# State-space groups: which engine makes the weighed tokens, the decay tables and the rests of weight chunks

## What was changed

GpSimd gets a program of its own for the groups: it makes s_spot (`table`), xdt and xe (`weighed`), and the rests of the weight chunks sbc of groups 1 to 7 and sx of groups 2 to 7. VectorE's program loses these instructions, and with them its waits for the copied tokens. The products on TensorE that read xdt wait for a new semaphore (s_xdt). An unused semaphore is dropped.

```diff
+              or x[0] == "sbc" and x[1] > 0 or x[0] == "sx" and x[1] > 1]   # rests made by GpSimd
...
+            def ssd_groups():                          # GpSimd
+                def table(nx):
+                    sg, st = nx // 4, nx % 4
+                    if nx:
+                        pool.wait_ge(s.r_in, R_IN + 2 * nx)
...
+                    g.do(pool.tensor_tensor(s_spot..., s_rows... , head_of..., ALU.mult), s.r_tbl)
+                def weighed(dst, weights, sg, st, d):
...
+                    return pool.tensor_tensor(dst[d], x, w.unsqueeze(2).to_broadcast([P, SR, SP_]), ALU.mult)
+                def step(sg, st):
+                    nx, ns = 4 * sg + st - 2, 5 * sg + st
+                    if st >= 2:
+                        for d in range(2):
+                            if nx:
+                                pool.wait_ge(s.s_y, 2 * (nx - 1) + d + 1)
+                            g.do(weighed(s_xdt, s_dt, sg, st, d), s.s_xdt)
+                        if nx + 1 < 4 * SG:
+                            table(nx + 1)
+                    if st < 5:
+                        for d in range(2):
+                            if ns:
+                                pool.wait_ge(s.s_st, 2 * (ns - 1) + d + 1)
+                            g.do(weighed(s_xe, s_te, sg, st, d), s.s_xend)
+                pool.wait_ge(s.gp_rows, 2)
+                table(0)
+                pool.wait_ge(s.gp_rows, 3)
+                for sg in range(SG):
+                    pool.wait_ge(s.str_out, NT * sg + 2)
+                    step(sg, 0)
+                    step(sg, 1)
+                    pool.wait_ge(s.str_out, NT * (sg + 1))
+                    for st in range(2, 6):
+                        step(sg, st)
+                        if st == 2 and sg + 1 < SG:
+                            chunk_rest(("sbc", sg + 1))
+                    if sg + 2 < SG:
+                        chunk_rest(("sx", sg + 2))
...
                 for d in range(2):                     # TensorE, ssd_outputs
+                    pe.wait_ge(s.s_xdt, 2 * nx + d + 1)
                     pe.wait_ge(s.r_w, R_IN + 2 * nx + d + 1)
...
                 if st >= 2:                            # VectorE, ssd_step
                     for d in range(2):
-                        v.do(dve.tensor_tensor(s_xdt[d], xt[d], over(s_dt[:, tile[d], hs[d]]), ALU.mult))
...
-                if st >= 2:
-                    ssd_spread(nx + 1)
-                if st < 5:
-                    for d in range(2):
-                        v.do(dve.tensor_tensor(s_xe[d], xt[d], over(s_te[:, tile[d], hs[d]]), ALU.mult), s.s_xend)
...
-                    dve.wait_ge(s.str_out, NT * g + 2)  # VectorE, ssd_groups
-                    dve.wait_ge(s.str_out, NT * (g + 1))
-                        if g + 1 < SG and st == 2:
-                            chunk_rest(("sbc", g + 1))
-                    if g + 2 < SG:
-                        chunk_rest(("sx", g + 2))
```

More of the change, by code:

```diff
@@ L210 @@
 FIRST_GIN = [("gin", PARTS[0], hg, 0) for hg in range(GH // HG)]
-POOL_RESTS = [x for x in SPLITS if x in FIRST_GIN or x[0] == "gz" or x[0] == "gout" and x[2] == 0]
+POOL_RESTS = [x for x in SPLITS if x in FIRST_GIN or x[0] == "gz" or x[0] == "gout" and x[2] == 0
+              or x[0] == "sbc" and x[1] > 0 or x[0] == "sx" and x[1] > 1]
 VEC_RESTS = [x for x in SPLITS if x not in POOL_RESTS]
@@ L338, in __init__ @@
         self.str_out = new("str_out")
+        self.s_xdt = new("s_xdt")
         self.s_xend = new("s_xend")
@@ L372, in __init__ @@
         self.s5_yd = new("s5_yd")
-        self.s5_gelu = new("s5_gelu")
         self.s5_u = new("s5_u")
@@ L1150, in rest_tokens @@
                              s.ht_copied if first + count == 4 else None)
+            def ssd_groups():
[3 more added lines that the diff above has]
+                        pool.wait_ge(s.r_in, R_IN + 2 * nx)
+                    heads = slice(SR * sg, SR * sg + SR)
+                    g.do(pool.tensor_tensor(s_spot.rearrange("p (r i) -> p r i", r=SR),
+                                               s_rows[:, st * P:(st + 1) * P].bitcast(F32).unsqueeze(1).to_broadcast([P, SR, P]),
+                                               head_of[:, heads].unsqueeze(2).to_broadcast([P, SR, P]), ALU.mult), s.r_tbl)
+                def weighed(dst, weights, sg, st, d):
+                    t = CHUNK_OF[d][st]
+                    x = s_xtok[sg % 2][:, t, :].rearrange("p (r c) -> p r c", r=SR)
+                    w = weights[:, t, 32 * d + SR * sg:32 * d + SR * sg + SR]
+                    return pool.tensor_tensor(dst[d], x, w.unsqueeze(2).to_broadcast([P, SR, SP_]), ALU.mult)
[27 more added lines that the diff above has]
+                        chunk_rest(("sx", sg + 2))
@@ L1152, in _ @@
             slot_numbers(0)
             rest_tokens(0)
+            ssd_groups()
             slot_numbers(1)
@@ L2977, in mix @@
                     act.wait_ge(s.s5_yd, t + 1)
-                    a.do(act.activation(yg[:, t, :], yg[:, t, :], ACT.Gelu_apprx_tanh), s.s5_gelu)
+                    a.do(act.activation(yg[:, t, :], yg[:, t, :], ACT.Gelu_apprx_tanh))
                     a.settle()
@@ L3605, in ssd_scalars @@
                 dve.wait_ge(s.tl_rows, 3)
-                v.do(dve.scalar_tensor_tensor(out=s_rows, in0=s_rows0.bitcast(F32), scalar=rest_rows, in1=ps[:, 1, :], op0=ALU.mult, op1=ALU.add))
+                v.do(dve.scalar_tensor_tensor(out=s_rows, in0=s_rows0.bitcast(F32), scalar=rest_rows, in1=ps[:, 1, :], op0=ALU.mult, op1=ALU.add), s.gp_rows)
                 dve.wait_ge(s.tl_act, 5)
-                v.do(dve.tensor_tensor(s_te, s_te, s_dt, ALU.mult))
+                v.do(dve.tensor_tensor(s_te, s_te, s_dt, ALU.mult), s.gp_rows)
                 for p in s_pre:
@@ L3612, in ssd_scalars @@
                 v.settle()
[L3614 to L3622, removed]
             def ssd_conv(g, i):
@@ L3648, in ssd_step @@
                 nx, ns = 4 * g + st - 2, 5 * g + st
-                xt = [s_xtok[g % 2][:, t, :].rearrange("p (r c) -> p r c", r=SR) for t in tile]
                 if st >= 2:
                     for d in range(2):
-                        v.do(dve.tensor_tensor(s_xdt[d], xt[d], over(s_dt[:, tile[d], hs[d]]), ALU.mult))
                         dve.wait_ge(s.r_in, R_IN + 2 * nx + d + 1)
@@ L3687, in ssd_groups @@
                     ssd_conv(0, i)
-                    if i == 2:
-                        v.settle()
-                        ssd_spread(0)
                 ssd_own(0)
```

## The computation

```python
# xs: tokens x heads x 64, dt: tokens x heads, B, C: tokens x 128, cum: running sum of dt*A
G  = C @ B.T                                     # 128 x 128, shared by the 4 heads
W  = G * exp(cum[:, None] - cum[None, :]) * tril # one table for each head
y  = W @ (xs * dt)                               # "xdt", the weighed tokens of the output
y += (C * exp(cum)) @ h                          # the state that comes in
h  = h * exp(total) + B.T @ (xs * dt * exp(total - cum))   # "xe", the weighed tokens of the state
```

## Baseline

| | |
|---|---|
| median of 3 runs | 3885.51 us (3883.05 to 3891.35) |
| span of the profiled execution | 3882.4 us |
| busy in the span | PE 3618.2 us (93%), DVE 1831.5 (47%), ACT 978.9 (25%), POOL 413.7 (11%) |
| the eight groups | 1622.6 to 2074 us of the span |
| 1740 to 1796 us (56 us) | PE busy 53.26, DVE 47.75, ACT 35.34, POOL 0; granted clock 1.00 |
| 2020 to 2075 us (55 us, last group) | PE busy 38.58, DVE 44.17, ACT 27.18, POOL 0; granted clock 0.75 |

### One profiled run, no edit

One profiled execution on the slowest core, in us unless ns is written; L12 is line 12 of the kernel. 1 busy time (PEld: TensorE's weight loads), 2 busy tenths in 40 slices (PEclk: granted clock), 3 DMA queues, 4 the chain that ended last, 5 costly groups with the idle time before them and its releaser, 6 DMA issues.

```text
span 3882.4 us, 52846 instructions
## 1 busy us (share of the span) xinstructions
PE 3618.2 (93%) x22292; PEld 2363.9 (61%) x22292; DVE 1831.5 (47%) x2974; ACT 978.9 (25%) x1881; POOL 413.7 (11%) x937
## 2 busy tenths in 40 slices
PE   7999999999999998999989988888898999999999
PEld 5788778876344444877766763222244443477887
DVE  4665356642121223588885540110146467845443
ACT  4522242233111112465664121000024300221000
POOL 1133013301000000000000000000040047300000
PEclk9999999998999999899998989999997999999999
DMA  5332323132989885221111428999922012232331
GB/s 212 117 94 65 120 96 98 49 131 109 378 336 384 333 336 213 82 88 55 55 44 46 133 105 350 420 421 421 403 81 66 22 46 65 73 120 66 109 108 55
DMA packets 277563, 631.42 MB, mean 163 GB/s; under 512 B 62544, under 2 KB 204368, under 8 KB 218448
## 3 DMA queue, kind: packets, MB, share of 16 engines
q1 hardware_dynamic: 274704, 627.40, 44.0%
q10 hardware_dynamic: 2624, 0.66, 0.1%
HBM read 611.75 MB, written 16.25 MB: 162 GB/s over the span
## 4 chain that ended last, share of the span: by engine, by line
PE 73%; DVE 12%; DMA 10%; ACT 4%; issue 2%; SPq 0%; DVEq 0%; ACTq 0%
PE ps L1760 11%; PE ps L2042 11%; PE ps L1766 4%; DMA arena<-moe_w_down 4%; PE ps L1333 4%; PE ps L1338 4%; PE ps L1329 4%; PE ps L2105 4%; DMA arena<-moe_w_up 2%; PE ps L2282 2%; DMA arena<-moe_w_gate 2%; PE ps L1667 2%; PE ps L1850 1%; DVE arena L3801 1%; ACT arena L2781 1%
## 5 line engine op out<-in xcount | busy, mean ns | idle before, releaser
L1760 PE MATMUL ps<-arena 128*64 128x512 f32 x3072 | 706.2, 599 | 74.4 <-DMA arena<-moe_w_down 24.1
L1760 PEld LDWEIGHTS ps<-arena 128*64 128x64 f32 x3072 | 206.0, 136 | 522.8 <-issue 375.8
L1329 PE MATMUL ps<-h_second,w_rest 128*128 128x512 f32 (+1 forms) x1088 | 360.3, 348 | 1.8 <-DVE h_second L3100 1.5
L3517 DVE SCALAR_TENSOR_TENSOR arena<-arena,ps 128x512 f32<-128x512 f32 (+1 forms) x48 | 30.2, 656 | 555.4 <-PE ps L1760 555.4
L1329 PEld LDWEIGHTS ps<-h_second,w_rest 128*128 128x128 f32 x1088 | 206.6, 190 | 29.0 <-DVE h_second L3100 3.7
L1333 PE MATMUL ps<-h_first,w_rest 128*128 128x512 f32 (+1 forms) x576 | 205.3, 372 | 0.6 <-DVE arena L3675 0.5
L2712 ACT ACTIVATE m_yx_lead<-ps 64x512 fp32r<-64x512 f32 x64 | 37.8, 591 | 613.5 <-PE ps L1760 612.7
L3525 DVE TENSOR_TENSOR m_yx_rest<-ps,m_yx_lead 64x512 fp32r<-64x512 f32 x64 | 44.1, 688 | 297.1 <-ACT m_yx_lead L2712 296.1
L3801 DVE TENSOR_TENSOR arena<-arena,ps 128x512 f32<-128x512 f32 x86 | 58.4, 687 | 266.1 <-ACT arena L3014 140.1
L1766 PE MATMUL ps<-arena 128*32 128x256 f32 x3072 | 175.7, 381 | 0.0
L2105 PE MATMUL ps<-arena 128*128 128x512 f32 x384 | 168.5, 595 | 0.7 <-ACT arena L2936 0.7
(11 more groups left out here) (575 smaller groups left out, 7276.9 us busy)
## 6 DMA issues: line engine op xcount, KB each, us to landing
arena<-moe_w_gate SPq DMA_DIRECT2D x128, 1024.0 KB, 8.8
arena<-moe_w_up SPq DMA_DIRECT2D x128, 1024.0 KB, 9.6
arena<-moe_w_down SPq DMA_DIRECT2D x128, 1024.0 KB, 11.7
arena<-ada_w SPq DMA_DIRECT2D x48, 1024.0 KB, 6.8
arena<-ffn_w_gate_up SPq DMA_DIRECT2D x22, 1024.0 KB, 5.1
arena<-gdn_w_in SPq DMA_DIRECT2D x16, 1024.0 KB, 9.1
arena<-w_in SPq DMA_DIRECT2D x28, 512.0 KB, 4.0
arena<-ssd_w_x SPq DMA_DIRECT2D x8, 1024.0 KB, 4.9
```

Source lines behind the costliest of these rows:

```text
L1329: rests = lambda k: pe.matmul(out, wh[:, k, cols_], hT_lo[k][:, x], start=False, stop=(tail_from is not None and k == KD - 1))
L1760: mm = pe.matmul(ps[CAPX * h:CAPX * h + CAPX, bank, :], x[:, 0:CAPX], w[:, 512 * h:512 * h + 512], **flags)
```

## A guess before measuring

TensorE was taken to bound the eight groups, so work off VectorE counts only where it ends a TensorE wait. Terms of 9 + 3 + 2 = 14 us less gave 3872 us, range 3861 to 3882.

## On the chip

Change in run time: +1.6%.

The changed kernel takes 3948.34 us (median of 4 runs, 3944.80 to 3956.92) beside 3885.07 us before: the ratio is 1.0163, with a 95% interval of 1.0150 to 1.0175, or 63 us slower. Its profiled execution has a span of 3943.0 us, 60.6 us over that of before.

What follows compares the result with a forecast made beforehand.

Steps and rivals of the forecast that it cites:

- 2.4 us to spare behind the sbc rest: Tightest place: rest of sbc ends at 1759.3, both xdt at 1760.8, TensorE wants them at 1763.2; 2.4 us to spare.
- The strongest way to a slower kernel: GpSimd's spread-operand operations take twice as long or slow VectorE's; xdt 2 to 3 us late in seven groups; 3893 us; slower 0.07.
- the 723 that were assumed: GpSimd was taken to need 723 ns where VectorE took 419, slower but keeping up.
- the wait for the decay product: TensorE's 10.6 us, nearly all in the last group: VectorE's xdt before the mask comes off, 0.7 us in four steps, 3 us.
- The sum of 14 us: Gain over the whole stretch from three waits of TensorE: 9 + 3 + 2 us.
- the wait for xe: TensorE's 9.5 us at each group's second state product: GpSimd makes xe once the old one is read; about 9 us back.
- The wait for the state update: TensorE's 9.0 us of waits for VectorE's state update were to stay, that chain being untouched.
- the wait for tokens: VectorE's convolution starts some 0.6 us earlier before the waits for transposes of the last three groups: 2 us.

## Afterwards

### Why the prediction was wrong

**The main cause.** The 13 rests of weight chunks (128x2048, 4.5 to 4.8 us each) that GpSimd makes hold up VectorE. Each of them held one VectorE instruction with two SBUF inputs, issued while it ran, until it had ended itself: a state update of 0.42 us took 4.6, the last tap of a convolution, 1.02 us, took 5.2. TensorE waits for the first directly (33.4 us in all, 9.0 before) and for the second through ScalarE's silu and the transposes (26.0 us, 5.3 before). With the rests alone put back on VectorE the kernel took 3876.1 us instead of 3948.3; with the rests alone moved, and nothing else, it took 3965.6 instead of 3885.6. So the rests cost 72 to 80 us, and everything else in the change gains 9.5 (3876.1 beside 3885.6).

**That it is a lock and not slowness or lateness** is shown by a kernel with each rest cut into four instructions: same engine, same order, more time on GpSimd in sum (6.0 us for a rest instead of 4.68), and 52 us came back (3896.4 us), as VectorE got in between the pieces after less than 1 us. Instructions with an input in PSUM kept their 684 and 420 ns throughout, one of them in the midst of a rest that held the next instruction for 4.26 us. This is the rule of the Trainium skill, "SBUF — State Buffer", section "Who interferes with whom": a VectorE instruction with two SBUF inputs contends with a GpSimd instruction that reads SBUF, because "its second input comes through the shared read interface", and what they contend for is "an exclusive lock". The traces agree: 4.58 us for the update that was issued 0.2 us behind a rest of 4.50. The lock has two sides in them: where such a VectorE instruction was issued at the same moment as a rest of the changed kernel or before it, the rest took 4.8 us instead of 4.5.

**The slow clock makes the waits dearer.** Of the 66 us that seven groups lose, 39 are idle time and 27 are the same products run slower: the granted clock is 0.92 over the stretch instead of 1.00. Behind a wait of 4.7 us for the state update it stood at 0.50 for 5.6 us. With the rests back it is 1.00 and the 27 us are gone (TensorE is busy 382.0 us, 380.5 before).

**The step that failed.** The forecast took GpSimd's and VectorE's instructions as independent, each with the duration that it has alone, and asked only whether GpSimd would be done in time; it found 2.4 us to spare behind the sbc rest. That was true and beside the point: GpSimd's results were hardly ever waited for (3.8 us in all, 0.5 at most). What GpSimd's instruction does to VectorE while it runs was left out of the sum. Each rest took 2.28 us of work off VectorE and made it stand still for 3.8 to 4.2 us instead, in front of an instruction that TensorE waits for. So 14 us less became 63 us more.

**The strongest way to a slower kernel** named contention between the two engines, VectorE's operations made slower among it, at 3893 us and with a chance of 0.07. It put it in the wrong place and far too small: it looked for GpSimd's operations with spread operands as the cause and for xdt 2 to 3 us late in each group, and not for the rests. TensorE's waits list none for xdt. GpSimd's 128x256 products did take 756 ns in the mean (616 median), close to the 723 that were assumed, and did little harm: they hold VectorE up for no more than their own length, 905 ns instead of 684 for the Ce product, and with the rests back the wait for the decay product behind it is 11.0 us, 10.6 before.

**The sum of 14 us was near, its terms less so**, with the rests back on VectorE. Of the wait for xe, 9.5 us, about 9 were to go; 5.9 went (3.6 us left, for GpSimd). The wait for the state update was to stay at 9.0 and fell to 4.3. Of the wait for the decay product about 3 us were to go, in the last group; there it stayed (10.0 before, 10.2 with the rests back), and the last group became 3.1 us shorter all the same (41.4 us instead of 44.5), mostly because its wait for xe fell from 2.4 to 0.2 us. So that term came out by luck. Of the wait for tokens 2 us were to go and 1.3 went (5.3 to 4.0). The seven groups took 398.7 us instead of 406.4. In the medians that kernel is 9.5 us faster than before, two thirds of the forecast; its profiled execution is 12.7 us shorter, but it is the fastest of eight, and 2.3 us of that lie ahead of the first group.

**What stays open.** With the rests in four pieces the kernel is still 20 us slower than with the rests back. In the profiled executions 11.4 of 19.3 us lie in the seven groups, where TensorE's wait for the state update is longer (11.9 us instead of 4.3) and that for the tokens too (5.7 instead of 4.0); 4.8 us lie ahead of the first group, where the code of the two kernels is the same. The remainder was not taken apart. Why the rests alone cost 80 us without the rest of the change and 72 with it was not looked into either.

### What to carry to other kernels

Work moved from VectorE to GpSimd isn't free because GpSimd is idle: list the VectorE instructions with two SBUF inputs that may be issued while it runs, and give each the whole length of the GpSimd instruction as a wait. Two SBUF inputs aren't the only sign: the product with one SBUF input took up to 881 ns instead of 481 beside GpSimd, while those with an input in PSUM kept their time. Long elementwise instructions are the ones to keep away from GpSimd beside a chain on VectorE (13 of them cost 72 us here); short ones, 0.6 to 1.0 us when undisturbed, were worth moving (9.5 us). If a long one has to be there, cut it: four pieces brought back 52 of 63 us. And where TensorE is the engine that waits, the wait costs more than its length, since the clock may be at half behind it.

### What the runs showed of the hardware that was not expected

The hold goes both ways and instruction by instruction. With a rest in four pieces the update on VectorE took at most 1.36 us, and GpSimd's pieces were stretched in turn: 1.26 us is the shortest, and four together took 5.33 us beside the state update and 6.65 beside the convolution. By an estimate from the shortest, four undisturbed pieces would take 5.0 us beside 4.5 for one whole rest, so the cut itself costs about 0.5 us. The hold stretches the recorded duration of the held instruction and doesn't appear as idle time or as a wait for GpSimd in any view; only max against median (4600 ns against 424) gives it away.

A wait of TensorE for 4.7 us was followed by 5.6 us at 0.50 of the clock, so that about 3 us were lost on top, half of the 5.6 (an estimate).
